# A hybrid decoder layer: the weights of the later phases are cast once into bf16 DRAM scratch and loaded from there

## The edit

Six scratch tensors in DRAM take bf16 copies of the later phases' weights. Casting DMAs from DRAM to DRAM on GpSimd's queue fill them, issued at the start of phase 1. Phases 2 and 3 then load SBUF from the copies with a few large DMAs on SyncE's queue. The small w_rg_a and w_rg_i loads stay on GpSimd's queue.

```diff
+    wr_b = nc.dram_tensor("wr_b", [D, 4096], BF16, kind="Internal").ap()
...
+    w2_b = nc.dram_tensor("w2_b", [DFF, D], BF16, kind="Internal").ap()
...
             op('vector', 'memset', [], ['kmT'], ap=kmT.rearrange("p a b -> p (a b)"), constant=0.0)
+
+            def precast(dst, src, c_lo, c_hi, nm):
+                nr = src.shape[0] // 128
+                for r_ in range(nr):
+                    for c0 in range(c_lo, c_hi, 2048):
+                        c1 = min(c0 + 2048, c_hi)
+                        dma('gpsimd', dst[r_ * 128:(r_ + 1) * 128, c0 - c_lo:c1 - c_lo], src[r_ * 128:(r_ + 1) * 128, c0:c1], 'pc' + nm, [], [nm], nowaw=True)
+
+            precast(wr_b, w_in_d, 1536, DIN, 'wr_b')
+            precast(wpa_b, wpa_d, 0, D, 'wpa_b')
+            precast(wpr_b, wpr_d, 0, D, 'wpr_b')
+            precast(wo_b, wout_d, 0, D, 'wo_b')
+            precast(w1_b, w1_d, 0, DFF, 'w1_b')
+            precast(w2_b, w2_d, 0, D, 'w2_b')
...
+            wr_v = wr_b.rearrange("(t p) c -> p t c", p=128)
             for g in range(8):
                 if g == 4:
...
-                    for kt in range(4):
-                        dma('gpsimd', wpa[:, kt, :], wpa_d[kt * 128:(kt + 1) * 128, :], 'wpa', [], ['wpa'], nowaw=True)
-                    for kt in range(8):
-                        dma('gpsimd', wpr[:, kt, :], wpr_d[kt * 128:(kt + 1) * 128, :], 'wpr', [], ['wpr'], nowaw=True)
-                for dt_ in range(8):
-                    dma('gpsimd', wr[:, dt_, g * 512:(g + 1) * 512], w_in_d[dt_ * 128:(dt_ + 1) * 128, 1536 + g * 512:1536 + (g + 1) * 512],
-                        'wr%d' % g, [], ['wr%d' % g], nowaw=True)
-            for kt in range(8):
-                dma('gpsimd', wo[:, kt, :], wout_d[kt * 128:(kt + 1) * 128, :], 'wo', [], ['wo'], nowaw=True)
+                    dma('sync', wpa, wpa_b.rearrange("(t p) c -> p t c", p=128), 'wpa', ['wpa_b'], ['wpa'], nowaw=True)
+                    dma('sync', wpr, wpr_b.rearrange("(t p) c -> p t c", p=128), 'wpr', ['wpr_b'], ['wpr'], nowaw=True)
+                dma('sync', wr[:, :, g * 512:(g + 1) * 512], wr_v[:, :, g * 512:(g + 1) * 512], 'wr%d' % g, ['wr_b'], ['wr%d' % g], nowaw=True)
+            dma('sync', wo, wo_b.rearrange("(t p) c -> p t c", p=128), 'wo', ['wo_b'], ['wo'], nowaw=True)
...
             for g in range(8):
-                for dt_ in range(8):
-                    dma('gpsimd', W1[:, dt_, g * 512:(g + 1) * 512], w1_d[dt_ * 128:(dt_ + 1) * 128, g * 512:(g + 1) * 512], 'w1_%d' % g, [], ['w1_%d' % g], nowaw=True)
+                dma('sync', W1[:, :, g * 512:(g + 1) * 512], w1_v[:, :, g * 512:(g + 1) * 512], 'w1_%d' % g, ['w1_b'], ['w1_%d' % g], nowaw=True)
             for g in range(8):
-                for f in range(4 * g, 4 * g + 4):
-                    dma('gpsimd', W2[:, f, :], w2_d[f * 128:(f + 1) * 128, :], 'w2_%d' % g, [], ['w2_%d' % g], nowaw=True)
+                dma('sync', W2[:, 4 * g:4 * g + 4, :], w2_v[:, 4 * g:4 * g + 4, :], 'w2_%d' % g, ['w2_b'], ['w2_%d' % g], nowaw=True)
```

More of the change, by code:

```diff
@@ L365, in build_nc @@
     scr_o = nc.dram_tensor("scr_o", [NCH, 128, 4 * CH], BF16, kind=skind).ap()
+    wr_b = nc.dram_tensor("wr_b", [D, 4096], BF16, kind="Internal").ap()
+    wpa_b = nc.dram_tensor("wpa_b", [512, D], BF16, kind="Internal").ap()
+    wpr_b = nc.dram_tensor("wpr_b", [D, D], BF16, kind="Internal").ap()
+    wo_b = nc.dram_tensor("wo_b", [D, D], BF16, kind="Internal").ap()
+    w1_b = nc.dram_tensor("w1_b", [D, DFF], BF16, kind="Internal").ap()
+    w2_b = nc.dram_tensor("w2_b", [DFF, D], BF16, kind="Internal").ap()
     scr_h = nc.dram_tensor("scr_h", [NCH, 128, 8 * CH], BF16, kind="Internal").ap()
@@ L870, in build_nc @@
             print('arena 2', AR.off)
+            w1_v = w1_b.rearrange("(t p) c -> p t c", p=128)
+            w2_v = w2_b.rearrange("(t p) c -> p t c", p=128)
             for g in range(8):
-                for dt_ in range(8):
-                    dma('gpsimd', W1[:, dt_, g * 512:(g + 1) * 512], w1_d[dt_ * 128:(dt_ + 1) * 128, g * 512:(g + 1) * 512], 'w1_%d' % g, [], ['w1_%d' % g], nowaw=True)
+                dma('sync', W1[:, :, g * 512:(g + 1) * 512], w1_v[:, :, g * 512:(g + 1) * 512], 'w1_%d' % g, ['w1_b'], ['w1_%d' % g], nowaw=True)
             for g in range(8):
-                for f in range(4 * g, 4 * g + 4):
-                    dma('gpsimd', W2[:, f, :], w2_d[f * 128:(f + 1) * 128, :], 'w2_%d' % g, [], ['w2_%d' % g], nowaw=True)
+                dma('sync', W2[:, 4 * g:4 * g + 4, :], w2_v[:, 4 * g:4 * g + 4, :], 'w2_%d' % g, ['w2_b'], ['w2_%d' % g], nowaw=True)
             def load_xC(t):
```

## The computation

```python
h = rmsnorm(x, norm1_w[l])
z = h @ w_in[l]                                  # 1024 x 5632
q, k, v, xr, yr, ga, gr = jnp.split(z, split_points, axis=-1)
...                                              # q, k norms
o_attn = moba_attention(qh, kh, vh, rel_bias)    # top-3 past blocks of 256 and the own one
xr = causal_depthwise_conv(xr, conv_w[l], conv_b[l])
hr = rg_lru(xr, w_rg_a[l], b_rg_a[l], w_rg_i[l], b_rg_i[l], lru_lambda[l])
o_rnn = hr * jax.nn.gelu(yr)
merged = sigmoid(ga + b0) * (o_attn @ w_proj_attn[l]) + sigmoid(gr + b1) * (o_rnn @ w_proj_rnn[l])
x = x + merged @ w_out[l]
h2 = rmsnorm(x, norm2_w[l])
x = x + jnp.square(jax.nn.relu(h2 @ w_ff1[l])) @ w_ff2[l]   # 1024 x 4096 and back
```

## The kernel as it stood

| what | value |
|---|---|
| median of two runs | 3169.56 us (3166.47 to 3172.66) |
| the profiled execution's own time; its span | 3167.88 us; 3166.0 us |
| spans of the eight cores | 3153.3 to 3166.0 us |
| phase 1: stretch; PE busy; granted clock | 0 to 1118 us; 880.70 us; 0.86 |
| phase 2: stretch; PE busy; granted clock | 1118 to 2163 us; 830.52 us; 0.90 |
| phase 3: stretch; PE busy; granted clock | 2163 to 3166 us; 917.73 us; 0.97 |
| GpSimd busy over the span | 450.4 us |

### One profiled run, no edit

How to read it: one execution, slowest core, us unless ns; L and a number is a source line. 1 busy time by engine, 2 the same in 40 slices (tenths; PEclk the granted TensorE clock), 3 DMA queues, 4 the chain that set the end, 5 groups by cost and what they waited for, 6 DMA issues and landing times.

```text
span 3166.0 us, 48955 instructions; the slowest of 8 cores (3153.3 to 3166.0 us)
## 1 busy us (share of the span) xinstructions
PE 2628.9 (83%) x16722; PEld 1292.9 (41%) x16722; DVE 1138.2 (36%) x2148; ACT 1642.6 (52%) x2915; POOL 450.4 (14%) x485
## 2 busy tenths in 40 slices
PE   1787779788979935888888888895799999999999
PEld 0445546455545511333333333342344444444444
DVE  2553442414141115655555555541122222222221
ACT  0566668595959927766766766731122222222220
POOL 3000000000000043222222222226100100100100
PEclk9977798797979966999999999997899999999999
DMA  6110010100000085021021021118821022022021
GB/s 109 59 54 26 23 48 15 34 22 28 15 28 9 2 156 87 1 74 47 27 74 44 30 74 38 36 54 150 130 80 60 21 80 67 14 80 67 23 72 47
DMA packets 66158, 166.55 MB, mean 53 GB/s; under 512 B 9667, under 2 KB 30316, under 8 KB 63724
## 3 DMA queue, kind: packets, MB, share of 16 engines
q1 hardware_dynamic: 34428, 129.60, 12.9%
q0 software_dynamic: 31488, 33.83, 7.4%
HBM read 151.07 MB, written 46.15 MB: 62 GB/s over the span
## 4 chain that ended last, share of the span: by engine, by line
PE 60%; ACT 15%; DVE 10%; issue 8%; POOL 3%; DMA 2%; another core or an unknown queue 0%; DVEq 0%; ACTq 0%; SPq 0%; POOLq 0%
PE bank L407 60%; ACT arena L407 13%; DVE arena L407 10%; POOL arena L412 3%; ACT L407 2%; DMA arena<-w_rg_a 1%; DMA arena<-x 1%; DVEq L237 0%; POOL arena L407 0%; DMA arena<-scr_w 0%; ACTq L237 0%; DMA arena<-pvec 0%; DMA arena<-w_rg_i 0%; DMA scr_o<-arena 0%
## 5 line engine op out<-in xcount | busy, mean ns | idle before, releaser
L407 PE MATMUL bank<-arena 128*128 128x512 bf16 (+7 forms) x16722 | 2628.9, 314 | 533.0 <-DVE arena L407 224.8
L407 PEld LDWEIGHTS bank<-arena 128*128 128x128 bf16 (+4 forms) x16722 | 1292.9, 103 | 1868.6 <-issue 928.2
L407 ACT ACTIVATE arena<-bank 128x512 bf16<-128x512 f32 (+3 forms) x1600 | 778.5, 587 | 551.9 <-PE bank L407 532.2
L407 POOL TENSOR_TENSOR arena<-arena 128x512 bf16<-128x512 f32 (+1 forms) x272 | 326.8, 1209 | 1509.5 <-ACT arena L407 744.5
L407 ACT ACTIVATE arena<-arena 128x512 f32<-128x512 f32 (+4 forms) x578 | 341.4, 595 | 334.1 <-DMA arena<-out 203.9
L407 DVE SCALAR_TENSOR_TENSOR arena<-arena 128x512 f32<-128x512 f32 (+2 forms) x321 | 273.6, 853 | 380.1 <-ACT arena L407 369.0
L407 ACT COPY arena<-bank 128x1024 bf16<-128x1024 bf16 (+2 forms) x160 | 134.4, 840 | 308.3 <-PE bank L407 280.3
L407 DVE TENSOR_TENSOR arena<-arena 128x512 bf16<-128x512 f32 (+1 forms) x228 | 137.0, 601 | 346.1 <-ACT arena L407 340.7
L407 ACT ACTIVATE arena<-bank,arena 128x512 f32<-128x512 f32 (+1 forms) x288 | 199.6, 729 | 96.2 <-POOL arena L407 59.4
L407 DVE SCALAR_TENSOR_TENSOR arena<-arena,bank 128x512 f32<-128x512 f32 x256 | 172.6, 684 | 203.8 <-ACT arena L407 104.2
L407 ACT ACT_TABLE_LOAD x129 | 165.5, 1283 | 154.3 <-PE bank L407 98.1
(11 more groups left out here) (17 smaller groups left out, 121.1 us busy)
## 6 DMA issues: line engine op xcount, KB each, us to landing
arena<-x SPq DMA_DIRECT2D x64, 512.0 KB, 4.6
out<-arena SPq DMA_DIRECT2D x64, 512.0 KB, 3.0
arena<-out SPq DMA_DIRECT2D x64, 512.0 KB, 4.2
arena<-w_in POOLq DMA_DIRECT2D x88, 128.0 KB, 20.9
scr_h<-arena SPq DMA_DIRECT2D x8, 1024.0 KB, 4.8
arena<-scr_h SPq DMA_DIRECT2D x8, 1024.0 KB, 6.1
arena<-w_ff POOLq DMA_DIRECT2D x64, 128.0 KB, 22.3
arena<-w_ff POOLq DMA_DIRECT2D x32, 256.0 KB, 52.7
```

Source lines behind the costliest of these rows:

```text
L407: return P.add(eng, lambda e, m=meth, kw=kw: getattr(e, m)(**kw), reads, writes, cost=cost)
```

## Timing with the edit

Change in run time: +5.4%.

The changed kernel takes 3340.43 us (median). Its ratio to the kernel before is 1.0538, 95% interval 1.0525 to 1.055: 5.4% slower. The profiled execution took 3340.0 us, its span on the slowest core is 3338.4 us, 172.4 us over the span before. Some executions of every kernel here are some per cent longer, with a lower granted clock on the cores of one die or both; ratios leave them out, and the rows of the casts alone are from core 3, on the undisturbed die of its profiled execution.

The account below looks back on a forecast made before the run. The prediction took the kernel as bound by its chain through TensorE and ScalarE, with weight-load gaps starting phases 2 and 3. It summed 3169.6 + 3 (phase 2) + 36 (phase 3) + 28 (phase 1) to about 3237 us, range 3180 to 3300.

Parts of the forecast that it names:

- the price of phase 1: Start of phase 1: casts delay some ten x tiles and the small start-up loads 2 to 3 us each, +28 us.
- The evidence for the price: Phase 1: an x load beside casts landed over 10 us after issue, against 4.6.
- the way to a faster kernel: Activations served among weights, casts free: phase 2 saves about 45 us, phase 3 about 30, giving 3095; over 2% faster: 0.06.
- Phase 2: forecast 3 us more: Start of phase 2: loads take 63 us, four unhindered recurrence pairs end at 1277 against 1273.74 before, +3 us.
- the 63 assumed: Start of phase 2: 13.6 MB of weights and 1.6 MB of activations take 63 us at 240 GB/s.
- Phase 3: forecast 36 us more: Start of phase 3: first x tile follows 16.8 MB of weights (70 us); second chunk starts at 2384, before 2348, +36 us.

## Afterwards

### Why the prediction was wrong

The main cause of the measured 5.4%: 30.4 MB of casts, issued at the start of phase 1, kept all 16 DMA engines busy from 28 to about 350 us, while the kernel's start is a chain of loads that are waited for one after the other. The casts alone, with nothing reading the copies, made the kernel 4.06% slower; with one row of each of their blocks of 128 moved and the same order of instructions, 0.26%. The other 40 us of the loss fell in phases 2 and 3, where the first activations stood behind the weights on SyncE's queue.

The direction was right (slower, 3237 us forecast, against 3340), and that casts and queue order would cost time was named. The step that failed is the price of phase 1, "Some ten tiles of the first three chunks and the small start-up loads are delayed 2 to 3 us each: +28 us". It was +132 us:

- The start-up loads. A 12 KB store and four loads of a bias table wait for each other. The loads went from 4.4 to 21.3 us (medians), the store took 10.77 us, about 9 more than before, and the first x tile, issued behind the fourth load, was issued at 110.78 us in place of 51.67, 59 us later. That tile then took 48.20 us to land in place of 16.61, behind a 1 MB constant that stands ahead of it on the same queue and went from 16.1 to 38.9 us. Together 91 us, before the first matmul on x. In the kernel before these loads were 3 to 5 us long and looked like nothing; they were priced like tile loads, 2 to 3 us each, though the store and three of them stand in full on the chain. With the casts held back to 190 us, 97 us of phase 1 came back.
- The x tiles behind it. Another 41 us were lost here. Five waits for x sum to 35.8 us, where ten tiles at 2 to 3 us were in the sum, and the changed order of instructions adds about 7 us that the forecast did not have.
- The evidence for the price was a load beside casts from DRAM to SBUF that landed over 10 us after issue, against 4.6 us for a free one: over 5 us more, yet only 2 to 3 us were charged for each load. The casts here go from DRAM to DRAM, over half of their bytes in rows of 8 KB read and 4 KB written, the rest in contiguous blocks. With the casts alone, the same bytes cut into rows of 2 and 1 KB, the small loads fell from 21.1 to 13.2 us and the loss from 4.06% to 1.89%. The Trainium skill's page "DMA: Bandwidth & Descriptors", section "Queues, rings and completion order", says that each DMA engine takes turns between its queues and changes only when a whole packet is done. The trace agrees in kind: fewer, longer packets beside a load make it land later. No run here counts how many packets of the casts go between two of a load's own, and none tells waiting at the engines from waiting in DRAM.

What held: that the queue serves the activations behind the weights. The same section of the Trainium skill says that an engine consumes a ring's descriptors in order; the trace agrees, with TensorE idle for 65.76 us before scr_h in phase 2. With the activations put ahead of the weights those two phases became 82 us shorter (33.5 and 48.7). So what the prediction named as the way to a faster kernel, a queue that serves activations among the weights, did not happen.

The sizes there, term by term:

- Phase 2: forecast 3 us more, measured 16.3. From the first weight load's issue to the first matmul were 61.3 us (1251.07 to 1312.32), close to the 63 assumed. The recurrence pairs were mis-sized: the first needs 36.2 us (1312.32 to 1348.50), the three others 73.4 us. The forecast took 24 us for each from the three later ones, and the 12 us more of the first are most of the difference.
- Phase 3: forecast 36 us more, measured 24.0. First to last issue of the 16.8 MB took 48.08 us and the first x tile landed 12.66 us after its issue: 61 us in place of 70. From there to the first big matmul it was 27 us in place of 34, and from there to the second chunk 121 us in place of 117.

Against the forecast these two terms were off by about 13 and 12 us in opposite directions and cancel, which is luck; phase 1 was short by 104 us, which is the whole miss (3340 against 3237).

### What to carry to other kernels

Before bulk traffic is moved to where "the DMA engines are idle", list the loads there that something waits for: a chain of small dependent loads pays the full extra latency each time, here some 16 us for each of three loads and 9 us for a small store. Start bulk copies behind that chain, and where they must overlap it try short rows: here they gave back 69 of 129 us. When weights move onto the queue that carries activations, put the first activations ahead of them: here that was worth 82 us, and with the casts held back as well the kernel came out 0.26% faster than before, in place of 5.4% slower.

### What the runs showed of the hardware

- A 256 KB load that lands in 4.4 us alone took 21.1 us beside DRAM-to-DRAM casts that write rows of 4 KB or whole blocks, and 13.2 us beside the same bytes in 1 KB rows. The short-row copy was the milder neighbour, though it kept the engines busy for longer (0.69 in place of 0.31 from 340 to 380 us).
- Issuing a DMA is not free for SyncE when much is under way: 16 loads of 1 MB took 48.08 us to issue, 3.0 us each and 5.5 at most, where the first of them took 0.38 us and a store elsewhere in the same trace takes 0.33. Whatever stands behind them in program order is held back by that too.
- GpSimd's queue used more engine time for the same bytes when most of them went to DRAM in place of SBUF: 8.8% of 3338.4 us for 33.82 MB is 115 GB/s while at work, against 144 GB/s in the kernel before.
